# Differential attention layer on eight cores: three split and three raw gate buffers, a fourth query buffer, and new orders of takes, loads, head norms and stores

### What is the reference?

```python
mod = c_act @ ada_w[i] + ada_b[i]
shift, scale, gate = jnp.split(mod[:, None, :], 3, axis=-1)
h = rmsnorm(x, norm_g[i]) * (1.0 + scale) + shift
q, k, v, gate = jnp.split(h @ w_in, ...)
# per head, two maps:
s = einsum(q, k) * dk ** -0.5 - slope * dist        # causal
p = softmax(s)
attn = p[:, :, 0] - lam * p[:, :, 1]
o = rmsnorm(attn @ v, subln_g) * (1.0 - lam_init)
y = (o * silu(gate)) @ w_out
x = x + gate_of_mod * y
return rmsnorm(x, final_g)
```

### What does the change do?

It gives the gate weights three pairs of split buffers and three raw ones (two and five before), the query weights a fourth pair of split buffers, moves a unit's rounding and splitting of x for the next unit ahead, takes the direct scores one step later, waits for other events before some loads and issues the column loads 2 and 3 before others, does the head norms by pairs of heads, interleaved with the last value products, and sends the last quarter of the output from ScalarE. GpSimd's scaling of the first value columns waits for the first exponential.

```diff
-WG_SLOTS = 5
+WG_SLOTS = 3
+WG_SPLITS = 3
 UNIT_WORK = (...
-             ("g", 4), ("b", 2), ("q", 2), ("c", 0), ("g", 5), ("e", 2), ("s", 5), ("g", 6), ("b", 3), ("s", 6), ("h", 1), ("g", 7), ("q", 3), ("l", 1), ("v", 1), ("g", 8), ("s", 7), ("c", 1), ("g", 9))
+             ("g", 4), ("b", 2), ("q", 2), ("c", 0), ("h", 1), ("g", 5), ("e", 2), ("s", 5), ("l", 1), ("g", 6), ("b", 3), ("s", 6), ("g", 7), ("q", 3), ("v", 1), ("g", 8), ("s", 7), ("c", 1), ("g", 9))
...
-    wq = [[at(f"wq_{v}{i}", kb + 4 * j, [P, HALF], F32R) ...] for i, kb in enumerate((134, 182, 190))]
+    wq = [[at(f"wq_{v}{i}", kb + 4 * j, [P, HALF], F32R) ...] for i, kb in enumerate((134, 174, 182, 190))]
...
         def load_wg(e):
             if e < 3:
                 sp.wait_ge(wkd_lo_ready, KSTEPS)
-            elif e < WG_SLOTS:
-                wait_k_step(sp, KSTEPS - 1)
             else:
                 sp.wait_ge(wg_lo_ready, e - WG_SLOTS + 1)
...
             elif d == 1:
-                sp.wait_ge(wg_lo_ready, G_STEPS)
+                sp.wait_ge(g_step, G_STEPS - 2)
...
-            load_wg(3)
-            load_wg(4)
             load_xs(2)
             load_xs(3)
             load_xs(4)
+            for e in range(WG_SLOTS, 2 * WG_SLOTS):
+                load_wg(e)
...
-                    if kind == "g" and n + WG_SLOTS < G_STEPS:
-                        load_wg(n + WG_SLOTS)
+                    if kind == "g" and n + WG_SPLITS + WG_SLOTS < G_STEPS:
+                        load_wg(n + WG_SPLITS + WG_SLOTS)
...
             load_wv(1)
             load_ada_g(0)
             load_xc(1)
+            load_xc(2)
             load_wv(2)
+            sp.wait_ge(g_step, G_STEPS)
+            sp.dma_start(c_again[:], c_in.broadcast_to((P, D))).then_inc(c_loaded, 16)
+            load_xc(3)
             load_wv(3)
-            sp.dma_start(c_again[:], c_in.broadcast_to((P, D))).then_inc(c_loaded, 16)
             load_ada_g(1)
             for d in range(KT):
-                if d + 2 < KT:
+                if 2 <= d < KT - 2:
                     load_xc(d + 2)
...
             def split_wg_hi(e):
-                if e < 2:
+                if e < WG_SPLITS:
                     act.wait_ge(d_ps, 2)
                 else:
-                    act.wait_ge(g_step, e - 1)
+                    act.wait_ge(g_step, e - WG_SPLITS + 1)
             def follow_gate(n):
-                if n + 2 < G_STEPS:
-                    split_wg_hi(n + 2)
+                if n + WG_SPLITS < G_STEPS:
+                    split_wg_hi(n + WG_SPLITS)
...
         # VectorE, query stage
-                if e - 1 in DIRECT_AT:
-                    take_direct(DIRECT_AT[e - 1])
+                if e == KSTEPS - 1:
+                    split_h_lo(0)
+                if e - 2 in DIRECT_AT:
+                    take_direct(DIRECT_AT[e - 2])
+            take_q(1)
             take_direct(5)
-            split_h_lo(0)
-            take_q(1)
             take_direct(6)
...
         # GpSimd
+            pool.wait_ge(p_ready, 1)
             scale_xc(0)
             scale_xc(1)
...
-            for half in range(2):
-                pool.wait_ge(o_ssq_ready, 4 * half + 4)
-                rsqrt_mean(o_rstd[:, 4 * half:4 * half + 4], ...)
+            for pair in range(H // 2):
+                pool.wait_ge(o_ssq_ready, 2 * pair + 2)
+                rsqrt_mean(o_rstd[:, 2 * pair:2 * pair + 2], ...)
...
         # TensorE, end of the value stage
-            spread_gate(1)
-            transpose_og(0)
+            value_product(KT - 1, (0, 1)).then_inc(o_done, 1)
+            value_product(KT - 1, (2, 3)).then_inc(o_done, 1)
+            spread_gate(1)
+            value_product(KT - 1, (4, 5)).then_inc(o_done, 1)
+            transpose_og(0)
+            value_product(KT - 1, (6, 7)).then_inc(o_done, 1)
+            transpose_og(1)
...
         # the last stores
-            for c in (0, 2, 1, 3):
+            for c in (0, 2, 1):
...
+            act.wait_ge(z_normed_by_act, CH // 2)
+            act.dma_start(out[:, D - BANK:D], y_out[:, D - BANK:D]).then_inc(stored, 16)
```

More of the change, by code:

```diff
@@ L189, in build_program @@
     hq = [at(f"hq_{v}", kb, [P, KT, P], F32R) for v, kb in (("hi", 198), ("lo", 68))]
-    wg_raw = [at(f"wg_raw{i}", kb, [P, BANK]) for i, kb in enumerate((76, 78, 80, 12, 14))]
-    wg = [[at(f"wg_{v}{i}", 82 + 4 * i + 2 * j, [P, BANK], F32R) for j, v in enumerate(("hi", "lo"))] for i in range(2)]
+    wg_raw = [at(f"wg_raw{i}", kb, [P, BANK]) for i, kb in enumerate((76, 78, 80))]
+    wg = [[at(f"wg_{v}{i}", kb + 2 * j, [P, BANK], F32R) for j, v in enumerate(("hi", "lo"))] for i, kb in enumerate((82, 12, 86))]
     gate_n = at("gate_n", 90, [P, D])
@@ L210, in build_program @@
     lam_rows = at("lam_rows", 106, [P, 4, DK])
-    wq = [[at(f"wq_{v}{i}", kb + 4 * j, [P, HALF], F32R) for j, v in enumerate(("hi", "lo"))] for i, kb in enumerate((134, 182, 190))]
+    wq = [[at(f"wq_{v}{i}", kb + 4 * j, [P, HALF], F32R) for j, v in enumerate(("hi", "lo"))] for i, kb in enumerate((134, 174, 182, 190))]
     c_row = at("c_row", 60, [P, D])
@@ L590, in _ @@
                 for n in last_gate_steps(place):
-                    if n + WG_SLOTS < G_STEPS:
-                        load_wg(n + WG_SLOTS)
+                    if n + WG_SPLITS + WG_SLOTS < G_STEPS:
+                        load_wg(n + WG_SPLITS + WG_SLOTS)
             load_wv(1)
@@ L660, in split_wq_hi @@
                     act.wait_ge(h_lo_ready, KT + 7)
-                elif e < 3:
-                    wait_k_step(act, KSTEPS - 3 + e)
-                else:
-                    wait_q_step(act, e - 3)
-                nc.scalar.activation(wq[e % 3][0][:], wq_raw[wq_slot(e)][:], ACT.Copy).then_inc(wq_hi_ready, 1)
+                elif e < 4:
+                    wait_k_step(act, KSTEPS - 4 + e)
+                else:
+                    wait_q_step(act, e - 4)
+                nc.scalar.activation(wq[e % 4][0][:], wq_raw[wq_slot(e)][:], ACT.Copy).then_inc(wq_hi_ready, 1)
             def exp_map(m):
@@ L679, in round_h @@
                     act.wait_ge(h_scaled, k - RAW_K + 1)
-                if k < 2:
+                if k == 0:
                     wait_k_step(act, KSTEPS - 1)
+                elif k == 1:
+                    wait_q_step(act, KSTEPS - 3)
                 elif k < 4:
@@ L701, in split_wg_hi @@
                 act.wait_ge(wg_loaded[e % WG_SLOTS], 16 * (e // WG_SLOTS + 1))
-                if e < 2:
+                if e < WG_SPLITS:
                     act.wait_ge(d_ps, 2)
                 else:
-                    act.wait_ge(g_step, e - 1)
-                nc.scalar.activation(wg[e % 2][0][:], wg_raw[e % WG_SLOTS][:], ACT.Copy).then_inc(wg_hi_ready, 1)
+                    act.wait_ge(g_step, e - WG_SPLITS + 1)
+                nc.scalar.activation(wg[e % WG_SPLITS][0][:], wg_raw[e % WG_SLOTS][:], ACT.Copy).then_inc(wg_hi_ready, 1)
             def follow_gate(n):
-                if n + 2 < G_STEPS:
-                    split_wg_hi(n + 2)
+                if n + WG_SPLITS < G_STEPS:
+                    split_wg_hi(n + WG_SPLITS)
                 if n % KT == KT - 1:
@@ L841, in _ @@
             take_qt_hi(3)
-            split_wg_hi(0)
-            split_wg_hi(1)
+            for e in range(WG_SPLITS):
+                split_wg_hi(e)
             for u in range(UNITS - 1):
@@ L872, in _ @@
                     split_xc_hi(1)
-                if place == WEIGH_PLACE + 1:
-                    split_wv_hi(0)
+            split_wv_hi(0)
             for d in range(KT + 1):
@@ L907, in _, with square_o @@
             act.wait_ge(gate_dotted, KT)
[L908 to L911, removed]
+            def square_o(pair):
+                act.wait_ge(o_done, pair + 1)
+                for h in range(2 * pair, 2 * pair + 2):
                     nc.scalar.activation(junk[:, h * DV:(h + 1) * DV], psB[:, h * DV:(h + 1) * DV], ACT.Square, accum_out=o_ssq[:, h:h + 1]).then_inc(o_ssq_ready, 1)
@@ L920, in split_ogT_hi @@
                 nc.scalar.activation(ogT[0][:, 4 * g:4 * g + 4, :], bank(psB, g).rearrange("p (k q) -> p k q", k=4), ACT.Copy).then_inc(ogT_hi_ready, 1)
+            square_o(0)
+            square_o(1)
             take_gate_row(0)
             take_gate_row(1)
-            square_o(0)
-            square_o(1)
+            square_o(2)
+            split_ogT_hi(0)
+            square_o(3)
             take_gate_row(2)
             take_gate_row(3)
-            split_ogT_hi(0)
+            split_wv_hi(KT + 2)
             split_ogT_hi(1)
-            split_wv_hi(KT + 2)
             split_wv_hi(KT + 3)
+            split_wv_hi(KT + 4)
             split_ogT_hi(2)
             split_ogT_hi(3)
-            for k in range(4, KT):
+            for k in range(5, KT):
                 split_wv_hi(KT + k)
@@ L939, in _ @@
             act.wait_ge(z_rstd_ready, 2)
-            act.wait_ge(z_gained, CH // 2)
             for c in range(CH // 2, CH):
```

(72 more changed lines are left out.)

### What does the profiler show before the change?

The page is one execution under the profiler, slowest core; times in us unless marked ns, Lnnn a source line. Parts: engine busy times, 40 slices in busy tenths (PEclk is TensorE's granted clock), DMA queues, the critical chain, the costliest instruction groups (busy, mean ns, idle before and its releaser), DMA issues.

```text
span 699.6 us, 8868 instructions; the slowest of 8 cores (687.1 to 699.6 us)
## 1 busy us (share of the span) xinstructions
PE 652.5 (93%) x3356; PEld 548.2 (78%) x3356; DVE 561.9 (80%) x637; ACT 365.7 (52%) x457; POOL 64.8 (9%) x44
## 2 busy tenths in 40 slices
PE   5899999999999888999999889999799999999994
PEld 3688788888886655888888778888699998997883
DVE  3698888999987766677877898975579989988985
ACT  2534345554566542756644333365675555567762
POOL 0000000000010000000001120101311232342000
PEclk9899999999999999999999999999999999999998
DMA  8999997999869450564646461536759999946891
GB/s 243 293 337 317 337 338 249 313 334 327 305 220 301 151 180 25 175 228 134 223 157 204 132 230 60 181 136 207 275 172 307 319 312 325 343 176 251 283 362 67
DMA packets 41371, 166.65 MB, mean 238 GB/s; under 512 B 4977, under 2 KB 5105, under 8 KB 30577
## 3 DMA queue, kind: packets, MB, share of 16 engines
q1 hardware_dynamic: 41330, 166.10, 71.6%
HBM read 165.03 MB, written 1.05 MB: 237 GB/s over the span
## 4 chain that ended last, share of the span: by engine, by line
PE 52%; DVE 21%; DMA 15%; ACT 5%; issue 3%; SPq 2%; POOL 1%; DVEq 0%; POOLq 0%; ACTq 0%
PE psA L1514 10%; PE psA L1370 8%; PE psB L1370 8%; PE psA L1449 8%; DMA ada<-ada_T 5%; PE psB L1607 4%; PE psA L1388 4%; DMA x_cols_raw<-x_cols 4%; PE psB L1477 3%; DMA lam_rows<-lam_in 2%; DMA wg_raw<-w_g 2%; DVE wg_lo L948 2%; PE psB L1431 2%; DMA wv_raw<-w_vo 2%; DVE wq_lo L948 2%
## 5 line engine op out<-in xcount | busy, mean ns | idle before, releaser
L706 ACT ACTIVATE wg_hi<-wg_raw 128x512 fp32r<-128x512 f32 x64 | 40.1, 628 | 74.6 <-PE psB L1477 64.3
L1119 DVE SCALAR_TENSOR_TENSOR ada<-ada,c_row 128x2048 f32<-128x2048 f32 x32 | 73.1, 2285 | 4.2 <-DMA ada<-ada_T 4.1
L1514 PE MATMUL psA<-attn_T_hi,x_cols_hi 128*128 128x512 f32 x192 | 66.5, 346 | 4.9 <-DVE x_cols_lo L948 4.1
L1514 PE MATMUL psA<-attn_T_hi,x_cols_lo 128*128 128x512 f32 x192 | 67.0, 349 | 0.0
L1514 PE MATMUL psA<-attn_T_lo,x_cols_hi 128*128 128x512 f32 x192 | 66.8, 348 | 0.0
L948 DVE TENSOR_TENSOR wg_lo<-wg_raw,wg_hi 128x512 fp32r<-128x512 f32 x64 | 47.4, 742 | 18.9 <-ACT wg_hi L706 18.7
L1449 PE MATMUL psA<-hT_hi,q_tilde_hi 128*128 128x384 f32 (+5 forms) x192 | 57.4, 353 | 0.9 <-DVE scores L1056 0.4
L1321 POOL TENSOR_TENSOR x_cols_raw<-x_cols_raw,key_rstd 128x1024 f32<-128x1024 f32 x16 | 42.8, 2678 | 157.1 <-DMA x_cols_raw<-x_cols 157.1
L1449 PE MATMUL psA<-hT_lo,q_tilde_hi 128*128 128x384 f32 (+5 forms) x192 | 55.3, 342 | 0.0
L1449 PE MATMUL psA<-hT_hi,q_tilde_lo 128*128 128x384 f32 (+5 forms) x192 | 55.2, 342 | 0.0
L647 ACT ACTIVATE wkd_hi<-wkd_raw 128x512 fp32r<-128x512 f32 x32 | 20.2, 632 | 60.3 <-PE psB L1370 37.9
(11 more groups left out here) (183 smaller groups left out, 1653.5 us busy)
## 6 DMA issues: line engine op xcount, KB each, us to landing
ada<-ada_T SPq DMA_DIRECT2D x32, 1024.0 KB, 14.6
wv_raw<-w_vo SPq DMA_DIRECT2D x32, 1024.0 KB, 7.5
wq_raw<-w_q SPq DMA_DIRECT2D x32, 512.0 KB, 6.5
wg_raw<-w_g SPq DMA_DIRECT2D x64, 256.0 KB, 4.8
ada_gate<-ada_T SPq DMA_DIRECT2D x16, 1024.0 KB, 7.3
xT<-x_T SPq DMA_DIRECT2D x16, 512.0 KB, 15.3
wkd_raw<-w_kd SPq DMA_DIRECT2D x32, 256.0 KB, 11.7
wk<-w_k SPq DMA_DIRECT2D x16, 512.0 KB, 6.7
```

Of the source, the lines that this page charges most:

```text
L706: nc.scalar.activation(wg[e % 2][0][:], wg_raw[e % WG_SLOTS][:], ACT.Copy).then_inc(wg_hi_ready, 1)
L1119: nc.vector.scalar_tensor_tensor(out=ada[n % 4][:], in0=ada[n % 4][:], scalar=1.0, in1=c_row[:], op0=ALU.mult, op1=ALU.mult, accum_out=mod ...
L1514: last = nc.tensor.matmul(psA[:, to + P * jb0:to + P * (4 * half + 4)], xc[d % 2][a][:, kt, :], aT[b][:, attn_row(4 * half, kt), jb0 % 4:4 ...
```

### How long did it take before?

| what | us |
|---|---|
| median of 3 runs (lowest to highest) | 703.28 (702.35 to 705.08) |
| the profiled execution's own time | 701.78 |
| its span, slowest core (all cores) | 699.6 (687.1 to 699.6) |
| TensorE matmul busy | 652.5 (93%) |
| VectorE busy | 561.9 (80%) |
| ScalarE busy | 365.7 (52%) |
| GpSimd busy | 64.8 (9%) |
| DMA | 166.65 MB, 238 GB/s in the mean |

### What happened to the run time?

Run time went down by 2.6%.

The changed kernel takes 684.89 us in the median of 10 runs (683.16 to 687.35), the kernel before, run beside it, 703.92. The ratio is 0.974 with a 95% interval of 0.972 to 0.976: 2.6% faster, about 18 us. Runs in which the cores of one die had a lower clock are left out of this and all other comparisons (two of the ten of the kernel before, whose other eight have a median of 702.8 us), and where too few remained for an interval, the single times are given.

The account below looks back on a forecast made before the run. The prediction took TensorE as the limit from 200 to 500 us, with short waits on VectorE's splits. Terms of 6 + 4 + 4 + 1 = 15 us, about 11 after the next limit, gave 692.5 us, between 684 and 701.5.

Parts of the forecast that it names:

- largest term: Query weights, 200 to 500 us: fourth query buffer, with direct scores taken one step later, removes 6 of 7.5 us waiting.
- TensorE, not VectorE or the DMA engines, limits the middle of the kernel, by short waits on split weights: 200 to 500 us: TensorE limits, yet waits 7.5 us for query weights and 7.9 us for gate weights split by VectorE.
- the query waits come from a shallow ring of buffers, and the fourth buffer with the later takes removes 6 us: Query weights: splits wait for TensorE to release a buffer; fourth buffer and later direct scores save 6 of 7.5 us.
- the third gate buffer brings 4 us: Gate weights, 200 to 500 us: third split buffer saves 4 of 7.9 us, as fewer raw buffers make loads later.
- the load of the third columns, moved forward, brings 4 us: Before the values: loading third columns ahead of value and conditioning loads cuts TensorE's standing and slow products, 4 us.
- head norms and store bring 1 us: After the values: pairwise norms remove most of 1.4 us idle TensorE; with the store on a second queue, 1 us.
- some of the 15 us in sum meets the next limit, so that 11 remain: Whole kernel: of 15 us in sum, some meets DMA or VectorE as next limit, leaving about 11 us.
- gate term: Gate weights, 200 to 500 us: third split buffer saves 4 us of TensorE's 7.9 us wait.
- query term: Query weights, 200 to 500 us: fourth buffer with later direct scores saves 6 us of TensorE's 7.5 us wait.
- column term: Before the value stage: moving the third columns' load forward saves 4 us of standing and slow products.
- three raw gate buffers might hold up ScalarE by 2 us a unit, 16 us in all: Gate loads, eight units: ScalarE and VectorE held up, 16 us, about 708 us; chance of slower by over 0.5%: 0.08.

### Why the time fell by 18 us where 11 were forecast

The change made the kernel 2.6% faster (684.89 against 703.92 us, ratio 0.974, 0.972 to 0.976; by the ratio about 18 us). The main cause is VectorE's order of work in the query stage: each take, in which VectorE reads a finished direct score out of PSUM, now stands one split of query weights later, so that waiting for the score no longer delays a split that TensorE needs next. The order of loads at the start of the value stage is second. With the old order of VectorE put back alone the kernel took 691.4 to 691.7 us and the query stage 77.8 us instead of 70.0; with nothing but the new order, the kernel before went to between 692.5 and 694.6 us.

The forecast, 692.5 us with a range of 684 to 701.5, had the direction right and the time 0.9 us inside the lower end of its range. That it lies inside is in part luck: the largest term had the wrong one of two edits as its cause, and it came near only because the change held both. Point by point:

- **That TensorE, not VectorE or the DMA engines, limits the middle of the kernel, by short waits on split weights**: right for the query stage, where those waits fell from 7.5 to 1.8 us and the stage by 8.4. In the score stage they fell from 7.9 to 1.3 us and the stage by only 3.4: there the next wait, also for VectorE, stood close behind.
- **That the query waits come from a shallow ring of buffers, and the fourth buffer with the later takes removes 6 us**: this step failed in its reason and in its size. With three buffers and the new order the query stage is 70.6 us, with four buffers and the old order 77.8, where the changed kernel has 70.0 and the kernel before 78.4. The ring was worth 0.6 us in either order: VectorE works in order, and a take that waits for a product held the splits behind it. Its idle 2.33 us ahead of each take in the trace before said so. The Trainium skill, page "Perfetto Trace Analysis", section "Optimization Strategy", says that a gap repeating on an engine that should be saturated can mean that there is too little buffer memory for the next tile. Here a gap of 1.05 us repeated every 5.81 us and a further buffer alone left the period at 5.82 us, so the measurement decides for the order. The size was off too (8.4 us, not 6). The row of waits counts less than a wait costs: it showed 1.05 us a cycle, while the cycle shortened by 1.32 us (5.81 to 4.49). A matmul is drawn longer than the step to the next one (0.39 us against 0.23), and that overlap hides a part of each gap. Besides, a wait of 1.0 us for VectorE's take of the second half of the queries went with the same edit; the forecast has no term for it.
- **That the third gate buffer brings 4 us**: too high. With the old gate rings put back alone the score stage is 2.5 us longer and the time 1 to 3 us, at the edge of what can be told. The rings took the wait for gate weights from 7.5 to 1.3 us, but the wait for VectorE to empty a score bank grew from 2.6 to 7.7 us.
- **That the load of the third columns, moved forward, brings 4 us**: right, with the mechanism. With the old order of loads put back alone the time is 688.3 to 689.6 us, 3.4 to 4.7 us longer, TensorE stands 4.4 us, and its next 36 products take 8.37 us instead of 6.52. The forecast's own readings, about 4 us of standing and 1.9 us of slow products, add up to more than the 4 us that it took; the slowest core's value stage fell by 6.3 us.
- **That head norms and store bring 1 us**: about half. The head norms' stage went from 9.15 to 8.6 us, and the projection with the end behind it stayed at 54.5. The forecast had most of 1.4 us of TensorE's waits there going; 0.8 us stayed. Neither the norms nor the store were tried alone.
- **That some of the 15 us in sum meets the next limit, so that 11 remain**: this failed. The gate term did meet one (above), but the query term and the column term came out larger than taken. The slowest core is the one that counts, and it stood longest at the column load: 6.3 us of the value stage went there where the median core gained 2.5. The gain of the query stage was not given back at the column load, which the same change moved forward; with VectorE's order alone the value stage was 154.0 us in the median core instead of 151.5.
- **That three raw gate buffers might hold up ScalarE by 2 us a unit, 16 us in all**: it did not come. ScalarE's waits for gate loads went from 10.2 to 11.6 us in the whole score stage, which became shorter; the loads landed in 3.4 us in the median instead of 4.8.

The single undoings cost 6.7 (VectorE's order), 4 (loads), about 2 (gate rings) and 0 us (fourth query buffer, order in the unit). They sum to some 13 of the 18 us. What the rest is was not isolated: the head norms' stage has 0.55 of it; the starts of GpSimd's scaling, of the second column load (put back only together with the gate rings) and of the first value split changed too and were not tried alone.

### What carries over to other kernels?

When an engine that works in order shows idle time just before an instruction that waits for a product, look at what stands behind that instruction: moving it one place down can be worth more than a further buffer, and it costs no memory. Test a fix of buffers and a fix of order apart. Judge a late load on the slowest core, and look at it again after an earlier stage is made faster. When a wait is removed, compare the length of the stage and not the row of that wait, as another may take its place (7.5 to 1.3 us here, and 2.6 to 7.7).

### What did the runs show of the hardware?

With the old order of column loads a wait of 4.4 us of TensorE was followed by a stretch of 10 us with a mean granted clock of 0.83, and by 36 products in 8.37 us instead of 6.52: the wait cost 1.85 us beyond itself. Cut finer, the same core shows which level it was (the last three figures are granted clock, DMA share and GB/s):

```profile
489.40:490.20 0.80, 0.80 (x3) 0.67 (x4) 0.00 (x0) 0.80 (x2) 0.00 (x0) 0.96 1.09 461
490.20:493.00 2.80, 2.80 (x8) 2.18 (x7) 2.12 (x2) 1.88 (x2) 2.67 (x1) 0.50 0.71 246
```

A clock of 0.50 is the lower of the two levels, 1.2 of 2.4 GHz. In the kernel before, the cores that waited 3.0 to 4.2 us at this place (0, 3 and 5) show 0.83 to 0.85 in the 10 us behind it; those that waited 1.1 us (1, 2, 4 and 7) kept 1.00 and had a value stage of 151.4 or 151.5 us. The Trainium skill, page "TensorE: Matmul & The Clock Gate", section "HAM oscillation — how this bites in real kernels", describes products that start at the low clock after a wait for a DMA. This trace agrees that they are slow behind such a wait, by the 8.37 us, but not that they start so: the first 0.8 us still ran at 0.96.

Eight cores that run the same program differed by up to 6.3 us in the value stage alone (150.0 to 156.3 us in the kernel before), by whether one load came in time; with the load moved forward they differ by 1.0 us.
